# Two pairs of experts share one result and one combine in a mixture-of-experts kernel

**Profiler page.** How to read it: one execution, slowest core, us unless ns; L and a number is a source line. 1 busy time by engine, 2 the same in 40 slices (tenths; PEclk the granted TensorE clock), 3 DMA queues, 4 the chain that set the end, 5 groups by cost and what they waited for, 6 DMA issues and landing times.

```text
span 694.4 us, 9895 instructions
## 1 busy us (share of the span) xinstructions
PE 666.0 (96%) x3700; PEld 384.2 (55%) x3700; DVE 320.2 (46%) x662; ACT 218.8 (32%) x426; POOL 141.4 (20%) x161
## 2 busy tenths in 40 slices
PE   9999999999999999999989997999999999999993
PEld 6969878664343333435547975866534333343551
DVE  4767745744243232232267466574324324223226
ACT  4658661531112111111157245353111211111112
POOL 0404110062010010100057690006201001010001
PEclk9999999999999999999999999999999999999998
DMA  9990049899999999999997019379999999999992
GB/s 331 364 384 4 0 158 422 344 376 388 421 421 422 420 422 421 419 423 421 409 417 300 2 44 423 146 308 391 386 421 421 420 421 422 420 421 421 421 408 105
DMA packets 42974, 237.74 MB, mean 342 GB/s; under 512 B 3936, under 2 KB 4112, under 8 KB 18864
## 3 DMA queue, kind: packets, MB, share of 16 engines
q1 hardware_dynamic: 41920, 235.36, 83.4%
q10 hardware_dynamic: 576, 1.05, 0.4%
q0 software_dynamic: 432, 0.70, 0.3%
HBM read 236.04 MB, written 1.05 MB: 341 GB/s over the span
## 4 chain that ended last, share of the span: by engine, by line
PE 76%; DMA 7%; SPq 7%; DVE 5%; ACT 4%; issue 1%; DVEq 0%; ACTq 0%
PE psum L601 73%; DMA ring<-in_moe_w_up 4%; SPq L481 4%; DMA ring<-in_diff_w_qkv 3%; SPq L486 2%; PE psum L1097 1%; ACT ring_rounded L1420 1%; DVE ln_stats L1728 1%; SPq L466 1%; PE psum L989 1%; SPq L468 1%; PE psum L937 0%; ACT scratch L1322 0%; DVE psum L1754 0%; DVE small L2023 0%
## 5 line engine op out<-in xcount | busy, mean ns | idle before, releaser
L601 PE MATMUL psum<-ring,work 128*64 128x512 f32 (+2 forms) x1360 | 229.7, 489 | 1.0 <-DMA ring<-in_moe_w_up 0.5
L601 PEld LDWEIGHTS psum<-ring,work 128*64 128x64 f32 (+1 forms) x1360 | 99.6, 138 | 129.4 <-issue 105.6
L601 PE MATMUL psum<-ring,scratch 128*64 128x512 f32 x512 | 116.9, 598 | 0.9 <-ACT scratch L1569 0.9
L2204 DVE TENSOR_TENSOR scratch<-psum,scratch 128x256 f32<-128x256 f32 x32 | 13.6, 425 | 178.1 <-ACT scratch L1565 178.1
L2284 POOL COPY work<-work 128x512 f32 x60 | 37.3, 625 | 286.7 <-PE psum L601 271.7
L1558 ACT ACTIVATE x_T_rounded<-psum,small 128x512 fp32r<-128x512 f32 x64 | 43.8, 688 | 110.0 <-DVE scratch_rounded L2185 90.3
L1565 ACT ACTIVATE scratch<-psum 128x256 f32<-128x256 f32 x32 | 12.3, 384 | 201.0 <-PE psum L601 201.0
L601 PEld LDWEIGHTS psum<-ring,scratch 128*64 128x64 f32 x512 | 33.9, 136 | 67.9 <-issue 65.1
L601 PE MATMUL psum<-ring_rounded 128*128 128x256 f32 (+2 forms) x230 | 66.3, 309 | 0.0
L601 PE MATMUL psum<-x_T_rounded,scratch_rounded 128*128 128x512 f32 x144 | 63.0, 438 | 0.9 <-issue 0.8
L601 PE MATMUL psum<-ring_rounded,x_T_rounded 128*128 128x512 f32 x192 | 60.8, 398 | 0.0
(11 more groups left out here) (279 smaller groups left out, 841.1 us busy)
## 6 DMA issues: line engine op xcount, KB each, us to landing
ring<-in_moe_w_up SPq DMA_DIRECT2D x64, 1024.0 KB, 20.0
ring<-in_moe_w_gate SPq DMA_DIRECT2D x60, 1024.0 KB, 16.9
ring<-in_moe_w_down SPq DMA_DIRECT2D x60, 1024.0 KB, 20.0
ring<-in_diff_w_qkv SPq DMA_DIRECT2D x5, 2048.0 KB, 20.8
ring<-in_diff_w_o SPq DMA_DIRECT2D x1, 4096.0 KB, 19.0
ring<-in_moe_w_down SPq DMA_DIRECT2D x8, 512.0 KB, 23.4
ring<-in_mla_w_o SPq DMA_DIRECT2D x1, 4096.0 KB, 35.1
ring<-in_moe_w_gate SPq DMA_DIRECT2D x4, 768.0 KB, 6.5
```

Of the source, the lines that this page charges most:

```text
L601: return pe.matmul(dst, lhsT, rhs, start=start, stop=stop, skip_group_check=True)
L2204: dve.tensor_tensor(h_sb, psum[:, 6, FF:2 * FF], act_s, ALU.mult).then_inc(m["h_ready"], 1)
```

**Timings so far.**

| | before |
|---|---|
| median of 3 runs | 696.89 us |
| the profiled execution | 696.17 us, span 694.4 us |
| TensorE busy (matmul) | 666.0 us, 96% |
| VectorE, ScalarE, GpSimd busy | 320.2, 218.8, 141.4 us |
| read from HBM | 236.04 MB, 341 GB/s over the span |
| DMA rate in most 17 us slices of both expert layers | 420 to 423 GB/s |
| chain that ended last | PE 76%, DMA 7%, SyncE's queue 7%, DVE 5%, ACT 4% |

**Task.**

```python
def _grouped_moe(x, router_w, router_b, w_gate, w_up, w_down):
    ...
    combine = jnp.sum(jax.nn.one_hot(idx, N_EXPERTS, dtype=jnp.float32) * gate[..., None], axis=1).astype(t.dtype)
    y = jnp.zeros_like(t)
    for e in range(N_EXPERTS):
        h = jax.nn.silu(t @ w_gate[e]) * (t @ w_up[e])
        y = y + combine[:, e:e + 1] * (h @ w_down[e])
    return y.reshape(b, s, d)
```

**Patch.**

- Pair 0 stands alone, then pairs 1 and 2, 3 and 4, ... 13 and 14 share one result, and pair 15 stands alone: 9 sets (`SETS`) instead of 16 results. Down of both pairs of a set accumulates in the same two banks, and the set has one split into upper part and rest and one combine.
- The gate is multiplied into the hidden values (`hidden`) instead of into the result, except for pair 0.
- In the even pairs from 2 on the two experts change places, and windows are shifted so that rows of the two pairs of a set do not meet; the routing gets more small operations for it.
- The second column half of a pair's down (`down(i - 1, 1)`) runs behind gate and up of the next pair. `y_ps` is now counted there.
- The last pair's up weights come in three loads (`LAST_UP_PARTS`), and TensorE begins with the first.
- The path for too many rows is rebuilt (not taken here); some semaphores are shared.

SyncE's waits for pairs 3 to 14 are as before. The core of the diff:

```diff
-RESIDUAL_PAIR = 4
+LAST_UP_PARTS = (3, 6, 8)
+RESIDUAL_PAIRS = (4, 6, 8, 10)
...
+SETS = PAIRS // 2 + 1
...
+def swapped(i):
+    return i >= 2 and i % 2 == 0
+
+
+def expert(i, j):
+    return 2 * i + (1 - j if swapped(i) else j)
...
                 i, s = PAIRS - 1, (PAIRS - 1) % SLOTS
                 sp.wait_ge(*mo[l]("gu_ps", i - 2))
-                load_gate_up(l, i, s)
+                load_gate_up(l, i, s, (0,))
+                for part, ks in enumerate(slice(a, b) for a, b in zip((0,) + LAST_UP_PARTS, LAST_UP_PARTS)):
+                    sp.dma_start(slot_pair(s)[:, :, 1, ks, :],
+                                 both_experts(moe_w_up, i).rearrange("e (p k) f -> p e k f", k=KD)[:, :, ks, :])\
+                      .then_inc((*last_up, rings[l][s]["up"])[part], 16)
                 sp.wait_ge(*mo[l]("y_ps", i - 2))
...
+                def down(i, c):
+
+                    if i % 2 == 1:
+                        pe.wait_ge(*m("y_act", i + c))
+                        pe.wait_ge(*m("y_dve", i + c))
+                    down_half(i % SLOTS, i % 2, c, i % 2 == 1 or i == 0, i % 2 == 0 or i == PAIRS - 1)\
+                        .then_inc(m[("y0_ps", "y_ps")[c]], 1)
...
+                def combine(n, c):
+
+                    pe.wait_ge(*m("g_ready", n + 1))
+                    pe.wait_ge(*m("y_act", 2 * n + c + 1))
+                    pe.wait_ge(*m("y_dve", 2 * n + c + 1))
...
+                    for t in range(TT):
+                        last = add_rows(t, c, pick_r, n == 0)
+                    last.then_inc(m["c_ps"], 1)
...
                         if i == PAIRS - 1:
-                            combine_previous(0)
-                        pe.wait_ge(*rings[l][s]("up", turn * 32))
-                        gate_or_up(1, s, buf).then_inc(m["gu_ps"], 1)
+                            down(i - 1, 1)
+                            combine(SETS - 2, 0)
+                            for part, (a, b) in enumerate(zip((0,) + LAST_UP_PARTS, LAST_UP_PARTS)):
+                                if part < len(last_up):
+                                    pe.wait_ge(last_up[part], 16 * (l + 1))
+                                else:
+                                    pe.wait_ge(*rings[l][s]("up", up_loads(i, s)))
+                                last = gate_or_up(1, s, buf, range(a, b))
+                            last.then_inc(m["gu_ps"], 1)
+                        else:
+                            pe.wait_ge(*rings[l][s]("up", up_loads(i, s)))
+                            gate_or_up(1, s, buf).then_inc(m["gu_ps"], 1)
...
                         gate_and_up(s, buf).then_inc(m["gu_ps"], 1)
-                        combine_previous(0)
+                    if i == 1:
+                        combine(0, 0)
                         transpose()
-                        combine_previous(1)
+                    elif 1 < i < PAIRS - 1:
+                        down(i - 1, 1)
+                        transpose()
+                        combine((i - 1) // 2, 1 - i % 2)
                     pe.wait_ge(*m("ht_sb", i + 1))
                     if i < PAIRS - 1:
                         pe.wait_ge(*rings[l][s]("dn", turn * 32))
-                        down(s, (m["y0_ps"], m["y_ps"]))
+                        down(i, 0)
+                        if first:
+                            down(i, 1)
...
+                        dve.wait_ge(*m("g_part", g_parts(i + 1)))
+                        dve.scalar_tensor_tensor(out=h_sb, in0=up, scalar=gate_col, in1=act_s, op0=ALU.mult,
+                                                 op1=ALU.mult).then_inc(m["h_ready"], 1)
```

**After the run.** New time over old: 1.0076, so slower.

The changed kernel takes 701.43 us (700.8 to 702.92, 4 runs) against 696.5 us before (695.39 to 696.91): a ratio of 1.0076, 95% interval 1.0056 to 1.0097. It is slower by 4.9 us. The profiled span is 699.4 us against 694.4 us.

What follows compares the result with a forecast made beforehand. The weight stream was taken to bound the expert layers; 2 x (3.2 gap - 2.5 tail) = +1.4 us plus some 0.3 us routing gave 698.4 us, between 693.5 and 702.5 (faster 0.24, same 0.24, slower 0.52).

Steps and rivals of the forecast that it cites:

- the tail: End of each expert layer: last down 6.8 us behind up weights' arrival instead of 9.27 us, saving 2.4 us a layer.
- the stream bounds the expert layers: Expert layers: a pair's weights take 14.9 us to stream, TensorE 12.8 us, so halving the combine shortens only hidden work.
- pair 4's load comes some 6 us later and empties the queue: Early in each expert layer: pair 4's down load issued at 506.5 instead of 500.55 us, some 3.2 us of empty queue.
- loads behind the late one are stuck too: Early in each expert layer: pair 5's loads held behind the same wait as pair 4's down load; no separate size.
- the hole is carried to the end by its whole length: Each expert layer: the gap of some 3.2 us shifts the layer's last weights by its whole length.
- Routing: Routing: five more small VectorE operations, costing some 0.3 us.

**Why the prediction was right in sign and short in size.**

The forecast was 698.4 us, 1.5 us slower; it came out 4.9 us slower, at 701.4 us.

**The measured loss has two causes of about the same size, a hole in the weight stream and a longer tail.** Both come from the half of each pair's down that now runs behind the next pair's gate and up. In the traces the expert layers became 6.6 us longer, 3.3 us by TensorE's later start on the last pair (the hole) and 3.3 us by its longer work from there (the tail), and the attention between gave 1.4 us back. One trace of each kernel shows their shares (us; the stage between lies from the last down of the first layer to SyncE's load of pair 3's down in the second, and holds the latent attention; the last column adds up what the first and the third differ by from the kernel before):

| kernel | start to last down, first layer | stage between | load of pair 3's down to last down, second layer | expert layers |
|---|---|---|---|---|
| before | 349.91 | 137.67 | 190.45 | |
| changed | 352.57 | 136.24 | 194.38 | +6.6 |
| changed, pair 1's down at once | 350.87 | 136.13 | 192.25 | +2.8 |
| changed, pair 14's down at once | 350.83 | 140.21 | 192.86 | +3.3 |
| changed, both at once | 348.75 | 138.99 | 190.82 | -0.8 |
| before, pair 4's down load held back | 351.37 | 139.65 | 193.36 | +4.4 |

The hole: pair 4's down weights go into pair 1's slot, and pair 1's down is now finished only behind pair 2's gate and up. Doing pair 1's down at once gave back 3.8 us of the 6.6 us, and holding the load back in the kernel before cost 4.4 us. In whole times these two kernels took 697.75 and 700.71 us, where the changed one took 701.43 us and the one before 695.95 us beside them. The tail: doing pair 14's down at once gave back 3.3 us. The whole time shows little of that (700.57 us); in the traced run of that kernel the stage between was 4.0 us longer than in the trace of the changed one.

**That the stream bounds the expert layers: right.** A halved combine and busy time down by 21 us bought nothing; even with both causes undone the expert layers became only 0.8 us shorter than before. In the changed kernel TensorE waits 23.6 us for up weights, against 0.5 us before.

**That pair 4's load comes some 6 us later and empties the queue: right, and over-sized.** Forecast was 506.5 us for the issue in the second layer and 3.2 us of empty queue; it was 508.20 us, 507.0 us when the later start of the layer (1.2 us) is taken off, and 2.3 us of missing bytes in each layer. The loads ahead of it lasted longer than was reckoned: in windows of 0.25 us the rate stayed above 350 GB/s to 507.25 us, or 506.0 us without the later start, where the forecast let it end at 505 us. The bytes of the late load came 1.6 us behind the issue, as was forecast, and the full rate after 2.3 us. That loads behind the late one are stuck too was right: pair 5's gate and up left 0.85 and 2.0 us after it. The wait stands in SyncE's program, ahead of the issue, and not in the queue. The Trainium skill says the same in "DMA: Bandwidth & Descriptors", section "Anatomy of one DMA — SWDGE (gpsimd) path": the DMA engines do not wait on semaphores, the issuing sequencer does, before dispatch. This trace agrees for loads issued by SyncE, as those of pair 5 go out within 2.0 us behind the late one.

**That the hole is carried to the end by its whole length: right for the stream, and half right for TensorE in the first layer.** The lag of bytes was 2.2 us at 180 us and 2.2 us at 340 us, and 2.3 us at 660 us. Of it TensorE felt 1.1 us in the first layer (the last gate began at 340.48 instead of 339.38 us) and 2.2 us in the second (671.10 instead of 667.64 us, less the layer's 1.23 us later start). Why it felt only half in the first layer was not followed up.

**The step that failed is the tail.** The forecast let the last down wait only for its last bytes, 6.8 us behind the arrival of up instead of 9.27 us, and credited 2.4 to 2.5 us a layer. It took the end to hang on the arrival of the up weights. It hangs on TensorE's work since the last gate: in both kernels TensorE comes to the last up when the weights are there or as good as there. That work was 10.5 and 10.4 us from gate to down and became 12.1 and 12.1 us. The second half of pair 14's down, 1.9 us, now lies in that stretch, while TensorE idles 1.3 to 1.4 us just ahead of it. The first layer of the trace before had shown it: up began at 344.32 us where the combine ahead of it had ended at 344.20 us, so the chain's name for that step, a load, was only the last of two that ended together. With the downs of pairs 1 and 14 both done at once, the stretch was 10.3 us and the kernel took 696.97 us, ratio 1.0015 (1.0000 to 1.0030) to the one before.

**That the time fell inside the range was in part luck.** The forecast added 6.4 us for two holes and 0.3 us for the routing and took off 5.0 us for two tails. In the traces TensorE felt 3.3 us of the holes, and the tails added 3.3 us. The holes were reckoned 3.1 us too dear and the tails 8.3 us too cheap, and the 1.4 us that the attention gave back were not in the sum. Errors of opposite sign left a miss of about 3.5 us.

**Routing, forecast at 0.3 us: nothing.** In the chains of waits the time from the output projection of the first attention to pair 0's transposes is 52.40 us before (100.62 to 153.02 us) and 52.43 us after (100.85 to 153.28 us).

**Not forecast: 1.4 us came back in the latent attention** between the layers. From the first layer's last down to SyncE's load of pair 3's down in the second it took 137.67 us before and 136.24 us after. In the chain of waits two VectorE steps there took 2.49 us before and 1.29 us after; why was not followed up.

The sum, from these: the first layer 2.66 us later (1.10 by the gate, 1.56 in the tail), 1.43 us back, the second 3.93 us later (2.23 and 1.70): 5.2 us, against 5.0 us of span.

**What to carry to other kernels.**

When work is moved behind other work, look at which buffer it releases, and at every load that is issued in order behind that release. Here the ring gave slack in the steady state, where later pairs released their slots late too and the stream lost 0.5 to 0.7 us a layer (pair 1's down done at once, all others deferred), but not where it is first refilled: there one late release opened a hole in a saturated stream, and it was still there at the end. And before crediting a shorter wait at the end of a stage, add up the work of the engine behind the last arrival; where an arrival and the engine end together, shortening one of them gives nothing. And read a stage's gain or loss in that stage of the traces: the whole time can hide it, as it did here for the tail.

**What the runs showed of the hardware.**

In the changed kernel TensorE ran ahead of the weights, and its clock fell. Windows after, second layer (window, its length, busy us of PE, PEld, DVE, ACT and POOL, granted clock, DMA share, GB/s):

```profile
600.00:604.00 4.00, 2.42 (x8) 0.93 (x10) 0.00 (x0) 0.00 (x0) 0.00 (x0) 0.73 1.01 422
604.00:608.00 4.00, 4.00 (x18) 1.53 (x16) 0.00 (x0) 0.00 (x0) 0.00 (x0) 0.84 1.02 424
...
628.00:632.00 4.00, 1.14 (x8) 0.37 (x6) 1.34 (x4) 0.00 (x0) 0.00 (x0) 1.00 1.01 422
632.00:636.00 4.00, 4.00 (x14) 1.40 (x11) 0.00 (x0) 0.00 (x0) 0.00 (x0) 0.57 1.01 422
```

After a window in which TensorE was busy for 1.14 of 4 us the next has a granted clock of 0.57, so most of it was at the lower level of 1.2 GHz; in the windows behind it the clock is at 2.4 GHz again (granted 1.00). Over the run the mean is 0.986, and it was 0.996 before. No cost of it shows here: the weights set the pace, and the lag of the stream behind that of the kernel before was 0.97 MB at 600 us, 0.95 MB at 640 us and 0.97 MB at 660 us.

In the latent attention a lower clock goes with lost time. The kernel before, the changed one and the one with pair 1's down at once kept 1.00 from 416 to 440 us. The other three kernels (changed with pair 14's down at once, changed with both, before with the load held back) fell to between 0.57 and 0.91 in some of these windows, and there the stage between the expert layers was 1.3 to 2.5 us longer than in the kernel before. How much of that the clock made, and whether the fall hangs on when the layer before ends or comes by chance, was not settled; each kernel has one trace. That longer stage is why doing pair 14's down at once shows less in the times of the traced runs than in their tails.
